# Global attention: the low part of one key unit in eight moved from VectorE to GpSimd, its row sums to TensorE

### What does this kernel compute?

```python
def global_axial_gqa(q, k, v, gq, gk):
    ...
    q = rmsnorm(q, gq).transpose(0, 2, 1, 3)
    k = rmsnorm(k, gk).transpose(0, 2, 1, 3)
    ...
    q = axial_rope(q, row, col)
    k = axial_rope(k, row, col)
    ...
    def one_block(qblk):
        s = jnp.einsum('bkgqd,bksd->bkgqs', qblk, k).astype(jnp.float32) * scale
        p = jax.nn.softmax(s, axis=-1).astype(v.dtype)
        return jnp.einsum('bkgqs,bksd->bkgqd', p, v)

def reference(...):
    ...
        out_a = global_axial_gqa(qa, ka, va, q_norm_a[l], k_norm_a[l])
        out_b = window_sink_gqa(qb, kb, vb, sink_b[l], rel_bias)
        mix = jnp.concatenate([out_a, out_b], axis=-1) @ w_o[l]
    ...
```

### What does the change do?

The seventh unit (`u == ASIDE`, 6) goes another way. ScalarE writes its exact exponential to an SBUF tile (`exact`, room that is idle in this stage) and not back to PSUM. VectorE leaves its subtraction out; GpSimd makes it, after the fold of the pass. GpSimd adds six units and not seven, so one add fewer, and TensorE makes the sums of the seventh unit by two more products with ones, as for the eighth. TensorE waits for a semaphore of GpSimd before it multiplies the seventh unit's low part, and starts the scores that follow in the same PSUM banks when ScalarE has read them.

```diff
-    BY_ADDS = UNITS - 1
+    BY_ADDS = UNITS - 2
+    ASIDE = UNITS - 2
...
+        aside_ready = sem("g_aside_ready")
...
+        exact = scratch["up_first"][:].rearrange("p k c -> p (k c)")[:, 0:2 * QB]
+
+        def lows_by(at):
+
+            return at + 1 - (at + UNITS - ASIDE) // UNITS
...
                 pool.drain()
                 nc.gpsimd.tensor_tensor(p_sum[:, s, 0:QB], p_sum[:, s, 0:QB], p_sum[:, s, QB:], ALU.add).then_inc(added, 1)
+                at = UNITS * n + ASIDE
+                pool.wait_ge(p_hi_ready, at + 1)
+                pool.wait_ge(probs_ready, at + 1)
+                at_least(pool, low_used, at - SLOTS + 1)
+                nc.gpsimd.tensor_tensor(p_lo[:, at % SLOTS], exact, p_hi[:, at % SLOTS].bitcast(F32), ALU.subtract).then_inc(aside_ready, 1)
...
+                if at >= SLOTS and before % UNITS == ASIDE:
+                    act.wait_ge(aside_ready, before // UNITS + 1)
                 nc.scalar.activation(p_hi[:, slot], scored, ACT.Exp).then_inc(p_hi_ready, 1)
-                nc.scalar.activation(scored, scored, ACT.Exp).then_inc(probs_ready, 1)
+                if u == ASIDE:
+                    at_least(act, aside_ready, n)
+                nc.scalar.activation(exact if u == ASIDE else scored, scored, ACT.Exp).then_inc(probs_ready, 1)
...
-                    if n > 0 or u > 0:
+                    if (n > 0 or u > 0) and (u - 1) % UNITS != ASIDE:
                         low(n if u else n - 1, (u - 1) % UNITS)
...
-                at_least(pe, p_lo_ready, at - 1)
+                if (at - 2) % UNITS == ASIDE:
+                    at_least(pe, probs_ready, at - 1)
+                elif at >= 2:
+                    pe.wait_ge(p_lo_ready, lows_by(at - 2))
...
                 for e in range(2 if u >= BY_ADDS else 0):
                     last = nc.tensor.matmul(ob_ps[:], ones_low[:], p_hi[:, slot, e * QB:(e + 1) * QB], start=False, stop=False)
                 last.then_inc(high_used, 1)
-                pe.wait_ge(p_lo_ready, at + 1)
+                if u == ASIDE:
+                    pe.wait_ge(aside_ready, n + 1)
+                else:
+                    pe.wait_ge(p_lo_ready, lows_by(at))
```

### Where does the old version spend its time?

How to read it: one execution, slowest core, us unless ns; L and a number is a source line. 1 busy time by engine, 2 the same in 40 slices (tenths; PEclk the granted TensorE clock), 3 DMA queues, 4 the chain that set the end, 5 groups by cost and what they waited for, 6 DMA issues and landing times. The chain is left out here.

```text
span 2709.3 us, 34573 instructions
## 1 busy us (share of the span) xinstructions
PE 2596.2 (96%) x11730; PEld 2096.9 (77%) x11730; DVE 1903.5 (70%) x2469; ACT 1395.0 (51%) x2082; POOL 974.7 (36%) x688
## 2 busy tenths in 40 slices
PE   7999979999999998989997999999999999999998
PEld 5888847777777776978785888778887888888886
DVE  5566569999999986875558777797774344456665
ACT  3333248888887886873335444554443333323431
POOL 1111159898899895430001333243332000000000
PEclk9999979999999998999998999999999999999999
DMA  5333242211321104734754444644445445445555
GB/s 176 108 100 106 83 118 56 51 44 34 73 55 43 37 15 114 191 104 138 204 181 142 165 156 144 232 165 149 163 140 186 150 154 202 140 149 193 202 180 200
DMA packets 290395, 355.09 MB, mean 131 GB/s; under 512 B 53971, under 2 KB 203603, under 8 KB 289212
## 3 DMA queue, kind: packets, MB, share of 16 engines
q1 hardware_dynamic: 271896, 340.05, 40.3%
q10 hardware_dynamic: 18340, 13.03, 1.7%
HBM read 225.65 MB, written 117.85 MB: 127 GB/s over the span
## 5 line engine op out<-in xcount | busy, mean ns | idle before, releaser
L697 POOL TENSOR_TENSOR p_sum<-p_sum,p_hi 128x1024 f32<-128x1024 f32 x160 | 383.2, 2395 | 31.8 <-issue 16.0
L109 PE MATMUL f_pr<-d_w,d_s 128*128 128x512 f32 x896 | 354.9, 396 | 6.6 <-DVE d_s L1944 4.3
L111 PE MATMUL f_pr<-d_w,d_s 128*128 128x512 f32 x896 | 354.6, 396 | 0.0
L110 PE MATMUL f_pr<-d_w,d_s 128*128 128x512 f32 x896 | 354.5, 396 | 0.0
L111 PE MATMUL f_pr<-wide,u_w_lo 128*128 128x512 f32 x896 | 349.5, 390 | 0.0
L776 DVE TENSOR_TENSOR p_lo<-s_ps,p_hi 128x1024 fp32r<-128x1024 f32 x256 | 313.5, 1225 | 39.5 <-ACT s_ps L730 35.3
L729 ACT ACTIVATE p_hi<-s_ps 128x1024 fp32r<-128x1024 f32 x256 | 263.5, 1029 | 128.4 <-PE s_ps L825 128.3
L762 DVE TENSOR_REDUCE part_max<-m_ps 128x1 f32<-128x1024 f32 x251 | 305.6, 1217 | 15.3 <-PE m_ps L807 15.1
L730 ACT ACTIVATE s_ps<-s_ps 128x1024 f32<-128x1024 f32 x256 | 262.3, 1025 | 0.0
L1981 POOL TENSOR_TENSOR d_rstd<-d_var,d_half 128x1 f32<-128x1 f32 x16 | 11.8, 738 | 613.1 <-DVE d_var L2046 613.1
L1937 ACT ACTIVATE d_s<-d_s 128x1024 fp32r<-128x1024 f32 x112 | 118.7, 1060 | 209.7 <-DMA d_s<-act_blocks 209.5
(11 more groups left out here) (239 smaller groups left out, 5905.1 us busy)
## 6 DMA issues: line engine op xcount, KB each, us to landing
d_s<-act_blocks SPq DMA_DIRECT2D x112, 512.0 KB, 4.0
act_blocks<-u_s_out SPq DMA_DIRECT2D x128, 256.0 KB, 6.3
act_blocks<-u_a_sum SPq DMA_DIRECT2D x96, 256.0 KB, 2.4
d_w_raw<-in_w_ffn_down SPq DMA_DIRECT2D x80, 256.0 KB, 3.9
u_w_first<-in_w_ffn_up SPq DMA_DIRECT2D x16, 1024.0 KB, 6.1
u_w_raw<-in_w_ffn_up SPq DMA_DIRECT2D x16, 1024.0 KB, 6.1
d_w_raw<-in_w_ffn_down SPq DMA_DIRECT2D x32, 512.0 KB, 4.5
x_in<-in_x SPq DMA_DIRECT2D x16, 512.0 KB, 4.4
```

The costliest lines, as they stand in the source:

```text
L109: nc.tensor.matmul(out, stat_hi, mov_hi, start=first, stop=False)
L110: nc.tensor.matmul(out, stat_hi, mov_lo, start=False, stop=False)
L111: return nc.tensor.matmul(out, stat_lo, mov_hi, start=False, stop=last)
L697: nc.gpsimd.tensor_tensor(p_sum[:, s], first, p_hi[:, (UNITS * n + u) % SLOTS].bitcast(F32), ALU.add).then_inc(added, 1)
```

### How long did it take before?

| what | value |
|---|---|
| median of 3 runs | 2715.34 us (2715.18 to 2717.28) |
| profiled execution | 2711.1 us, span 2709.3 us |
| busy over the span | PE 96%, DVE 70%, ACT 51%, POOL 36% |
| from 600 to 1000 us, inside the 32 passes: low part on DVE (L776) | 158 times, 1225 ns |
| reduction of maxima on DVE (L762) | 157 times, 1217 ns |
| add on POOL (L697) | 119 times, about 2.40 us |
| fold and two combining adds on POOL (L701, L683, L687) | 20 times each, about 1.29 us each |
| ACT waiting for PE's scores | 74.8 us |
| POOL waiting for ACT's `p_hi` | 25.7 us |

### Faster or slower?

New time over old: 1.0245, so slower.

The changed kernel takes 2781.01 us, the median of 4 runs (2779.75 to 2785.42), against 2715.26 us before (a fourth run, of 2712.15 us, is counted in): 65.8 us more, a ratio of 1.0245 with a 95% interval of 1.023 to 1.026. The profiled execution took 2780.64 us, its span is 2778.8 us.

What follows compares the result with a forecast made beforehand. TensorE was taken as busy throughout, with a new loop through GpSimd setting the pass: 19.3 + 3.0 = 22.3 us against 20.25, some 2.1 us more. Over 31 to 32 passes that is 66 us: 2780 us, between 2765 and 2797.

Steps and rivals of the forecast that it cites:

- The loop and its two terms: Each pass: 19.3 us from GpSimd's first add to the low part, then 3.0 us to its next first add; 22.3 us.
- a loop through three engines: GpSimd's subtraction behind the fold stalls TensorE, delaying next scores, exponential and GpSimd's next pass; some 2.1 us more a pass.
- TensorE's two extra products: Two products with ones a pass on TensorE: 0.48 us a pass, 15 us over 32 passes, falling into the stall.
- off the path: The 1.23 us of work VectorE loses each pass was claimed not to matter, as TensorE has no idle time.
- Two sizes: The loop's extra time, some 2.1 us a pass, and the 31 to 32 passes it applies to: 66 us.
- The path to a time that is not slower: VectorE paces matmuls through PSUM, GpSimd catches up: 0.2 us a pass off, about 2709 us; chances faster 0.03, within 0.2% 0.02.

### Why was the prediction right?

It gave 2780 us, and the kernel takes 2781.01. The loop and its two terms held within 0.1 us; that the total came within 1 us owes something to luck. Point by point:

- **The main cause is a loop through three engines, and it is shown.** The prediction said that GpSimd's subtraction, put behind the fold, would end after TensorE wants it; that TensorE, which works in order, would hold back the next scores; that ScalarE's exponential of them is what GpSimd's next pass begins with; and so that nothing in this ring overlaps, 22.3 us a pass. The trace has 22.20 us from pass to pass against 20.27 before, and one wait of TensorE's matmuls on the subtraction in each pass, 22.2 us in 18 passes. The 1.93 us a pass are the main part of the 65.8 us. With all the same work, but the seventh unit's low products moved on TensorE to just ahead of the eighth's, the kernel took 2727.34 us, 53.7 us less than the changed one. With the subtraction ahead of the fold it took 2735.33 us, and the pass fell by 1.43 us, the length of the fold and its drain (1.46).
- **The terms of the loop held.** From GpSimd's first add to the end of the subtraction 19.3 us were forecast, and 22.20 - 2.93 = 19.27 measured; from there to the next first add 3.0 were forecast, and 2.93 measured. The subtraction was priced as an add, about 2.40 us, and takes 2.375.
- **TensorE's two extra products were rightly priced, and rightly left out of the sum.** Forecast was 0.48 us a pass and 15 us in all. With the products alone, and the subtraction still on VectorE, the kernel took 2729.8 us against 2715.18 us, 14.6 us or 0.46 us a pass. In the changed kernel they fill time in which TensorE would wait: without them most passes keep their 22.2 us and the kernel took 2789.01 us, no less. (The 8 us more were not forecast; see the last section.)
- **VectorE was off the path.** It lost 1.22 us of work a pass. In two kernels TensorE sets the pass and does the same work: with the two products alone VectorE makes eight subtractions a pass, with the seventh unit's low products put later it makes seven. Their passes are 20.73 and 20.68 us, so by one trace of each the relief is worth about 0.05 us a pass. In the changed kernel it only waits more, 50.3 us for the maxima's products between 600 and 1000 us where it was 5.8.
- **Two sizes were off and met in the sum, which is luck.** The prediction put 2.1 us on each of 31 to 32 passes, 66 us. The 31 intervals from the first pass to the last lost 60.8 us: 29 of them 1.93 each, the first 1.2 and the last 3.5. The last pass lost 3.8. In these two TensorE has few or no maxima to make, arrives earlier and waits longer (2.34 and 3.95 us against about 1.22), and its clock falls around these waits. In the last pass the product with ones that ends it no longer stands 0.15 us behind the fold but 6.47: the subtraction, the seventh unit's low products, the eighth unit's products at the low clock and ScalarE's copy come between. Less the add that is gone (2.40 + 0.16) that makes the 3.8. These 64.6 us are read from one execution of each kernel; the 65.8 are a difference of medians.
- **The path to a time that is not slower did not exist.** It wanted VectorE to be what paces the matmuls, and GpSimd to catch up in time. VectorE does not pace them, as the 0.05 us above show. GpSimd could not catch up: it is told to fold first, and the subtraction ends 19.3 us after the pass's first add, and by then TensorE's matmuls have stood idle for 1.22 us. The 0.2 us a pass that this path was to give had no working: 1.23 less 0.48 would be 0.75 us a pass, 24 us in all.

### What carries over to other kernels?

When work moves to an engine that is less busy, don't ask how full that engine is, ask when it would deliver, and what stands behind the waiting instruction in the consumer's fixed order. GpSimd had 10% of its time free and could hold all of the new work (with its product used later, the same work fitted into passes of 20.68 us), yet the pass grew by 1.9 us because the last thing that it makes in a pass was wanted before the first thing of its next pass could begin. Add up such a ring once around; if it is longer than the busiest engine's work, either use the product later or make it earlier, which here gave back 54 and 46 us. Neither gave a gain over the kernel before: 2727.34 and 2735.33 us stand against 2715.18, because TensorE was full and had two more products a pass to make.

### What did the hardware show that was not expected?

TensorE's granted clock can fall after a wait of less than 2 us. In the kernel that leaves out the seventh unit's products with ones, TensorE's matmuls stood idle for 1.67 us up to 419.70. The clock was granted in full before (1.00), at 0.52 in the 2 us from 420, which is near the lower level of 1.2 GHz, and in full again 4 us later. While it was low, matmuls took 0.63 us and not 0.40. The gap alone does not decide: it fell in the same way after waits of 1.74 and 1.64 us (at 710 and 867), but 1.67 us in the next pass and even 1.92 us (ended at 844.62) were followed by full clock. The next pass:

```profile
443.42 0.73 PE L871 MATMUL ob_ps<-p_lo,v_one 128*128 128x512 f32 x2 [1.67 <-POOL p_lo L714]
443.99 0.40 PE L844 MATMUL s_ps<-q_all,kt 128*128 128x512 f32 x1
```

The Trainium skill (TensorE: Matmul & The Clock Gate, Part 1) describes a clock with these two levels that falls when TensorE has been idle; the trace agrees on the levels and on the direction. In the changed kernel the waits were 1.18 to 1.51 us and the clock stayed at 1.00 in every 100 us from 400 to 1000 us; it fell only in the last two passes, where TensorE waited 2.34 and 3.95 us:

```profile
1063.41 1.22 PE L871 MATMUL ob_ps<-p_lo,v_one 128*128 128x512 f32 x2 [2.34 <-POOL p_lo L714]
...
1086.77 0.87 PE L871 MATMUL ob_ps<-p_lo,v_one 128*128 128x512 f32 x2 [3.95 <-POOL p_lo L714]
```

The times of single runs go with the clock. With the longer gaps, runs of 2782.69, 2783.97, 2794.05 and 2798.46 us had mean granted clocks of 0.977, 0.976, 0.972 and 0.971; in the changed kernel the three runs below 2782 us had 0.979 and the one of 2785.42 us had 0.976. So the clock is the likely cause of the 8 us between the two medians. That it makes the whole of them is not shown, since only one execution of each has a timeline, and these two are 2.05 us apart.
